# Expert weights of a mixture-of-experts layer: loads of 2 MB with 16 KB per partition, and a contraction order that follows them

## The diff under test

A load now takes two neighbouring units, 2 MB. Partition p gets rows 2p and 2p+1 of 256 rows of gate and up, or rows 4p to 4p+3 of 512 rows of down, one run of 16 KB in memory either way. The pair that falls on the last two slots, which do not lie side by side, is loaded in two halves. A refill waits until both old units are used. So that the contraction still matches, `gather` takes every second column of h2 and `act_transposed` every fourth column of the activation as the stationary operand. In the ring, uT and Bn move to slot 5; the first loads of the experts are regrouped, so that units 4 and 5 come after units 0 and 1.

```diff
@@ -69,12 +69,12 @@
         banks = [ctx.enter_context(nc.psum_tensor(f"bank{i}", [P, 512], F32)) for i in range(8)]
 
 
+        uT = take("ring", 4 * SEQ).rearrange("p (m t) -> p m t", m=4)
+        Bn_flat = take("ring", 2 * 32 * 16)
         E = take("ring", 2 * 32 * P).rearrange("p (r k j) -> p r k j", r=2, k=32)
         masks = take("ring", TT * VW).rearrange("p (t n) -> p t n", t=TT)
         qk_gain = take("ring", QKW)
-        uT = take("ring", 4 * SEQ).rearrange("p (m t) -> p m t", m=4)
         uTr = take("ring", 4 * SEQ).rearrange("p (m t) -> p m t", m=4)
-        Bn_flat = take("ring", 2 * 32 * 16)
         Bn = Bn_flat.rearrange("p (r k c) -> p r k c", r=2, k=32)
         yT = Bn_flat.rearrange("p (m t) -> p m t", m=4)
         assert cursor["ring"] == RING * SLOT
@@ -146,7 +146,9 @@
             "dve_chain wr_ready pool_chain moe_sq moe_std h2_ready x1T_done x1T_low x1T_high partial_done partial_copied logit_done "
             "negmax_ready ex_ready route_ready rank_done wt_done wt_copied counted passes_known rstd2 acc_done summed "
             "out_stored").split()}
-        slot_full = [sem(f"slot_full{i}") for i in range(SLOTS)]
+        slot_full = [sem(f"slot_full{i}") for i in range(PRO)]
+        pair_full = [sem(f"pair_full{i}") for i in range(SLOTS // 2 - 1)]
+        late_full = [sem(f"late_full{i}") for i in range(2)]
         M = {n: sem("moe_" + n) for n in (
             "onehots gathered xT gw_ready swt scatter_w up_gate half_done gmin clipped sigm act_ready act_trans actT "
             "y_low y_high unit_used iota_ready").split()}
@@ -175,7 +177,6 @@
         w_o = a["w_out"][0].rearrange("(k p) n -> p k n", p=P)
         units += [(w_o[:, 2 * i:2 * i + 2, :], 1024) for i in range(4)]
         n_units = len(units)
-        pro_loads = [len(range(s, n_units, PRO)) if s < PRO else 0 for s in range(SLOTS)]
 
         def unit(n):
             cols = units[n][1]
@@ -317,26 +318,38 @@
 
         late_slots = [part(late, 0, SLOT), part(late, SLOT, SLOT), part(XT_flat, 5120, SLOT), part(XT_flat, 0, SLOT)]
 
+        def slot_at(s):
+
+            return ring[:, SLOT * s:SLOT * (s + 2)] if s < RING else late
+
         def slot(q, u):
 
             s = (q * UNITS + u) % SLOTS
             return ring[:, SLOT * s:SLOT * (s + 1)] if s < RING else late_slots[s - RING]
 
+        def landed(q, u):
+
+            s = (q * UNITS + u) % SLOTS
+            return pair_full[s // 2] if s < SLOTS - 2 else late_full[s % 2]
+
         def full(q, u, group):
 
-            s, turn = (q * UNITS + u) % SLOTS, (q * UNITS + u) // SLOTS
-            return slot_full[s], (group * (GROUP * UNITS // SLOTS) + (turn + pro_loads[s] + 1)) * 16
+            turn = (q * UNITS + u) // SLOTS
+            return landed(q, u), (group * (GROUP * UNITS // SLOTS) + turn + 1) * 16
 
         def moe_weights(sp, e, q, u):
 
-            full_now = slot_full[(q * UNITS + u) % SLOTS]
             if u < KT:
-                src = wgu[bass.ds(e, 1), P * u:P * (u + 1), :].rearrange("o p n -> p (o n)")
-                sp.dma_start(slot(q, u), src).then_inc(full_now, 16)
+                src = wgu[bass.ds(e, 1), P * u:P * (u + 2), :].rearrange("o (p i) n -> p (o i n)", i=2)
             else:
-                i = u - KT
-                src = wdn[bass.ds(e, 1), 2 * P * i:2 * P * (i + 1), :].rearrange("o (k p) n -> p (o k) n", p=P)
-                sp.dma_start(slot(q, u).rearrange("p (k n) -> p k n", k=2), src).then_inc(full_now, 16)
+                src = wdn[bass.ds(e, 1), 2 * P * (u - KT):2 * P * (u - KT + 2), :].rearrange("o (p i) n -> p (o i n)", i=4)
+            s = (q * UNITS + u) % SLOTS
+            if s < SLOTS - 2:
+                lo = slot_at(s)
+                sp.dma_start(lo, src).then_inc(landed(q, u), 16)
+            else:
+                for i in range(2):
+                    sp.dma_start(slot(q, u + i), src[:, SLOT * i:SLOT * (i + 1)]).then_inc(landed(q, u + i), 16)
 
         def table(eng, d, link):
 
@@ -433,7 +446,7 @@
 
                     sp.wait_ge(S["rout_even"], NB // 2)
                     sp.wait_ge(S["rout_odd"], NB // 2)
-                    for u in range(PRO, PRO + 4):
+                    for u in range(PRO + 1, PRO + 5, 2):
                         moe_weights(sp, 0, 0, u)
                 load_unit(n)
                 if n == U_OUT:
@@ -455,30 +468,28 @@
                 sp.dma_start(bgu[32 * r:32 * r + 32, :], a["b_gate_up"][0]).then_inc(S["bias_in"], 16)
 
             sp.wait_ge(S["z_ready"], 1)
-            for u in range(PRO + 4, UNITS):
+            moe_weights(sp, 0, 0, UNITS - 2)
+            for u in (2, 0, 4):
+                for s in range(u, min(u + 2, PRO)):
+                    sp.wait_ge(*freed[max(range(s, n_units, PRO))])
                 moe_weights(sp, 0, 0, u)
-            for u in sorted(range(PRO), key=lambda s: max(range(s, n_units, PRO))):
-                sp.wait_ge(*freed[max(range(u, n_units, PRO))])
-                moe_weights(sp, 0, 0, u)
-
-            for u in range(SLOTS - UNITS):
-                if u == 2:
-                    sp.wait_ge(S["xo_done"], 4)
-                if u == 3:
-                    sp.wait_ge(S["partial_done"], 1)
-                moe_weights(sp, 1, 1, u)
+
+            moe_weights(sp, 1, 1, 0)
+            sp.wait_ge(S["xo_done"], 4)
+            sp.wait_ge(S["partial_done"], 1)
+            moe_weights(sp, 1, 1, 2)
 
             def refill(n, e, q, u):
 
-                sp.wait_ge(M["unit_used"], n * UNITS + (u + 1 - SLOTS))
+                sp.wait_ge(M["unit_used"], n * UNITS + (u + 2 - SLOTS))
                 moe_weights(sp, e, q, u)
 
             for q in range(1, GROUP):
-                for u in range(SLOTS - UNITS if q == 1 else 0, UNITS):
+                for u in range(SLOTS - UNITS if q == 1 else 0, UNITS, 2):
                     refill(q, q, q, u)
             with sp.Fori(1, GROUPS) as g:
                 for q in range(GROUP):
-                    for u in range(UNITS):
+                    for u in range(0, UNITS, 2):
                         refill(g * GROUP + q, g * GROUP + q, q, u)
             sp.wait_ge(S["passes_known"], 1)
             fullest = sp.value_load(cnt_int[0:1, 0:1], min_val=0, max_val=SEQ)
@@ -1326,7 +1337,7 @@
 
                 for kt in range(KT):
                     for t in range(TT):
-                        ins = mm(banks[6][:, CAP * kt:CAP * kt + CAP], h2[:, t, P * kt:P * kt + P], G[:, t, :],
+                        ins = mm(banks[6][:, CAP * kt:CAP * kt + CAP], h2[:, t, 2 * P * (kt // 2) + kt % 2:2 * P * (kt // 2 + 1):2], G[:, t, :],
                                  start=t == 0, stop=t == TT - 1)
                 ins.then_inc(M["gathered"], 1)
 
@@ -1362,8 +1373,7 @@
 
                     pe.wait_ge(M["act_ready"], 2 * n + k + 1)
                     for j in range(4):
-                        kt = 4 * k + j
-                        ins = mm(bank[:, CAP * j:CAP * j + CAP], m_act[:, P * kt:P * kt + P], ident[0:CAP, 0:CAP],
+                        ins = mm(bank[:, CAP * j:CAP * j + CAP], m_act[:, 4 * P * k + j:4 * P * (k + 1):4], ident[0:CAP, 0:CAP],
                                  start=True, stop=True)
                     ins.then_inc(M["act_trans"], 1)
```

## The program it belongs to

```python
def _moe(h, w_router, b_router, w_gate_up, b_gate_up, w_down, b_down):
    ...
    def expert_block(args):
        xb, e = args
        gu = xb @ w_gate_up[e] + b_gate_up[e]          # [1024] x [1024, 2048]
        gate, up = gu[:, :D_EXPERT], gu[:, D_EXPERT:]
        gate = jnp.minimum(gate, SWIGLU_LIMIT)
        up = jnp.clip(up, -SWIGLU_LIMIT, SWIGLU_LIMIT)
        act = gate * jax.nn.sigmoid(SWIGLU_ALPHA * gate) * (up + 1.0)
        return act @ w_down[e] + b_down[e]             # [1024] x [1024, 1024]
    ...
```

## The kernel as it stood

| | |
|---|---|
| time, median of three | 1374.74 us |
| span of the profiled execution | 1374.3 us |
| TensorE busy | 1269.0 us, 92% |
| VectorE busy | 538.4 us, 39% |
| HBM read | 438.63 MB |
| DMA share and rate, 900 to 1300 us | 1.02, 418 GB/s |
| chain that ended last, share of TensorE / VectorE / DMA | 72% / 24% / 0% |

### Its profile

How to read it: one execution, slowest core, us unless ns; L and a number is a source line. 1 busy time by engine, 2 the same in 40 slices (tenths; PEclk the granted TensorE clock), 3 DMA queues, 4 the chain that set the end, 5 groups by cost and what they waited for, 6 DMA issues and landing times.

```text
span 1374.3 us, 16592 instructions
## 1 busy us (share of the span) xinstructions
PE 1269.0 (92%) x6293; PEld 644.2 (47%) x6293; DVE 538.4 (39%) x938; ACT 205.9 (15%) x374; POOL 202.5 (15%) x149
## 2 busy tenths in 40 slices
PE   6848569589999999999999999999999999999998
PEld 5413346357754444544444544444454444454443
DVE  5999997863361212322221312222231221322122
ACT  3301122112121111111101111110111111111010
POOL 3986565640020000000000000000000000000000
PEclk9879869899998999999999999999999999999999
DMA  9303101114687999999999999999999999999993
GB/s 286 120 13 123 61 31 62 62 58 189 189 350 270 416 417 418 418 417 416 417 417 417 418 419 416 417 417 418 419 418 418 417 417 417 419 418 418 418 418 145
DMA packets 103124, 440.19 MB, mean 320 GB/s; under 512 B 23024, under 2 KB 24496, under 8 KB 70224
## 3 DMA queue, kind: packets, MB, share of 16 engines
q1 hardware_dynamic: 103088, 439.71, 79.9%
HBM read 438.63 MB, written 1.05 MB: 320 GB/s over the span
## 4 chain that ended last, share of the span: by engine, by line
PE 72%; DVE 24%; issue 2%; ACT 1%; DMA 0%; DVEq 0%; SPq 0%; ACTq 0%
PE bank L1357 31%; PE bank L1404 17%; DVE rest L778 6%; PE bank L1329 5%; PE bank L1336 4%; PE bank L1366 4%; PE bank L1263 2%; DVE rest L979 2%; DVE rest L981 2%; PE bank L1373 1%; PE bank L1218 1%; PE bank L1257 1%; PE bank L1173 1%; DVE rest L385 1%; DVE rest L384 1%
## 5 line engine op out<-in xcount | busy, mean ns | idle before, releaser
L1357 PE MATMUL bank<-ring,rest 128*64 128x512 f32 x1536 | 337.2, 595 | 0.0
L1357 PEld LDWEIGHTS bank<-ring,rest 128*64 128x64 f32 x1536 | 110.0, 137 | 212.6 <-issue 208.5
L510 ACT ACTIVATE rest<-bank 128x512 f32<-128x512 f32 (+3 forms) x245 | 117.1, 501 | 477.8 <-PE bank L1404 222.9
L1404 PE MATMUL bank<-ring,rest 128*64 128x512 f32 x768 | 179.1, 621 | 0.0
L978 DVE TENSOR_SCALAR rest<-bank 64x512 f32<-64x512 f32 x64 | 43.7, 683 | 340.0 <-PE bank L1357 339.0
L1002 DVE COPY rest<-bank 64x512 f32<-64x512 f32 x32 | 21.9, 683 | 333.8 <-PE bank L1404 333.8
L1329 PEld LDWEIGHTS bank<-rest 128*128 128x128 f32 x1056 | 123.6, 196 | 27.1 <-issue 27.1
L1329 PE MATMUL bank<-rest 128*128 128x64 f32 x1056 | 128.2, 281 | 0.7 <-DVE rest L968 0.7
L662 ACT ACTIVATE rest<-rest 64x512 f32<-64x512 f32 x64 | 40.3, 630 | 497.8 <-DVE rest L978 497.8
L1357 PE MATMUL bank<-rest 128*64 128x512 f32 x512 | 112.6, 592 | 0.0
L1404 PEld LDWEIGHTS bank<-ring,rest 128*64 128x64 f32 x768 | 55.0, 143 | 104.9 <-issue 103.0
(11 more groups left out here) (242 smaller groups left out, 1014.9 us busy)
## 6 DMA issues: line engine op xcount, KB each, us to landing
ring<-w_gate_up SPq DMA_DIRECT2D x192, 1024.0 KB, 17.8
ring<-w_down SPq DMA_DIRECT2D x96, 1024.0 KB, 22.4
rest<-w_gate_up SPq DMA_DIRECT2D x64, 1024.0 KB, 18.4
rest<-w_down SPq DMA_DIRECT2D x32, 1024.0 KB, 23.2
ring<-w_in SPq DMA_DIRECT2D x19, 1024.0 KB, 7.4
ring<-w_out SPq DMA_DIRECT2D x4, 1024.0 KB, 5.9
ring<-w_ssm_branch SPq DMA_DIRECT2D x2, 1024.0 KB, 5.9
rest<-x SPq DMA_DIRECT2D x2, 512.0 KB, 3.8
```

Of the source, the lines that this page charges most:

```text
L510: copy = lambda o, i, **k: nc.scalar.activation(o, i, ACT.Copy, **k)
L1357: ins = mm(banks[4 + ch][CAP * half:CAP * half + CAP, :], XeT[:, kt, :], slot(q, kt)[:, D * half + 512 * ch:D * half + 512 * ch + 512], st ...
L1404: ins = mm(banks[7][CAP * half:CAP * half + CAP, :], acT[:, kt, :], w[:, 512 * half:512 * half + 512], start=kt == 0, stop=kt == KT - 1)
```

## On the chip

Change in run time: +6.9%.

The changed kernel takes 1469.7 us (median, 1468.74 to 1473.08) against 1374.5 us in the same rounds: 1.0693 times the time before, 95% interval 1.0676 to 1.071. The profiled execution spans 1466.6 us, 92.3 us more than the one before.

What follows compares the result with a forecast made beforehand. TensorE alone was taken to bound the expert stage, with no wait for loads. All terms were 0 us: 1374.7 + 0, about 1376 us with a little for the coarser start, 8 times in 10 between 1365 and 1402.

Steps and rivals of the forecast that it cites:

- What bounds the stage: Expert stage: TensorE alone sets the end, through its matmuls and VectorE's activation, with no wait for a load.
- Wider lead and coarser loads: 0 us: Expert loads: longer runs widen a lead nothing waits for, 0 us; pairs cost about 2 x 2.4 us of it, 0 us.
- The weight load holds its pace under a stride: 0 us: Strided stationary operands of gather and transposes: weight loads, 61 of 116 ns per gather matmul, keep their pace, 0 us.
- the way to slower: Activation's transposes: stride of four doubles 61 ns, 24 on the chain per pair, 23 us, 1398 us; gather doubled too, 1430 us.
- The clock: Down products: some take 9.51 us instead of 7.02 at a lower clock; a phase shift adds or spares one or two, 2.5 us each.

## Afterwards

### Why the prediction was wrong

It forecast 1376 us, no change, with 1402 us as the upper end; 1469.7 us came out, 95 us more than the 1374.5 us before.

**The main cause.** The changed kernel reads the stationary operand of the activation's transposes with a stride of four float32 values, 16 bytes. With this stride put alone into the kernel before, the loads untouched, it took 1469.35 us, 1.0682 times as long (1.0664 to 1.07). With the new loads kept and both strides taken out it took 1375.02 us, ratio 1.0000 (0.999 to 1.0009) to the kernel before. (Both kernels pair values with the wrong rows of weights; the amount of work is the same.) The loss has two parts. The transposes of the experts took 127.4 instead of 70.7 us, +56.7. The down products behind them, whose instructions did not change, took 277.5 instead of 241.4 us, +36.1, since TensorE's clock was at 1.2 GHz for part of each of the 32; before, it was so in 7. The gather, which collects the rows of an expert and has a stride of two, added 6.3. TensorE's waits for VectorE ahead of the transposes, 3.4 us before, went to nothing and gave back a little.

**What bounds the stage: right.** The prediction said that TensorE alone sets the end of the expert stage. TensorE sets the end and no load is waited for. The loads alone raised the rate from 418 GB/s to between 423 and 425 GB/s and moved the time by nothing.

**"Wider lead and coarser loads: 0 us": right.** The prediction gave faster loads no worth, as nothing waited for them, and took the lead that pairs cost as bearable. With the new loads and no stride, a load of 2 MB landed after 11.5 to 15.5 us, one of 1 MB before after 17.8 to 22.4, and the time stayed the same. But the lead was nearly spent before: when a stride of two happened to leave the clock up more and the kernel took 1366.89 us, its 1 MB loads made TensorE wait, 0.5 us for each of three units in a row. So the loads of 2 MB may have a worth once TensorE is faster; no run puts the two together.

**"The weight load holds its pace under a stride: 0 us": the step that failed.** It had no row behind it. For 16 instructions of the transposes the runs gave 1.93 us contiguous, 2.02 with a stride of two values, 2.94 with three, 3.9 with four. The 128 values of one weight load then lie in 32, 64, 96 and 128 pieces of 16 bytes; the last two cost 1.9 ns a piece (184/96 and 245/128), and the first two stay near the 120 ns that such an instruction takes anyway. The gather doubled in the same way with four, 3.72 to 7.66 us. No stride beyond four was run, so whether the price goes by the pieces touched or by the length of memory spanned stays open. The Trainium skill, in "SBUF — State Buffer", section "Door 1: The DMA port swizzle", says that SBUF has lines of 16 bytes and that at least two hits in a line are needed for full bandwidth; the runs agree, as two values per line cost 5% and one per line about 100%. The same place names 4 fp32 as how far one can stride for free; a stride of four took twice the time and one of three half as much again, and the measurement decides.

**The price of the way to slower: right mechanism, wrong size.** As its strongest way to a slower kernel the prediction did name that a stride of four doubles the weight load, and put 23 us on it (1398 us). First term: it split the 116 ns of such an instruction into 55 for its 64 moving columns and 61 for the weights and doubled only the 61, which makes 177 ns; measured were 239 to 245 ns. The moving columns do not add to the weight load here; they hide behind it, so the whole instruction doubles. This is read from two things: the time grows in proportion to the pieces from a stride of three to one of four, with nothing constant on top, and already in the trace before weight loads were busy for 1.86 of the 1.93 us of 16 contiguous instructions. The prediction also left 8 of the 32 transpose instructions of a pair of experts off the chain, as VectorE's share covered them before; once slow, they were all on it. That is 56.7 us where it had 23.

**The clock: the second term that was missing.** The prediction had slow down products as a matter of chance, one or two more or less at 2.5 us. In the kernel before, the clock was lowered in 7 of the 32. In the changed kernel, with transposes of 3.9 us in front, it was lowered in all 32. It is not the stride that does it: with every transpose done twice from contiguous operands (3.71 us) the kernel took 1467.97 us and the down products 275.9 us, 26 of 32 with a lowered clock, 0.56 in the first 4 us of one. With a stride of three, transposes of 2.94 us, 15 of 32 were slow, 8.71 us against 7.02 where both were looked at, and the kernel took 1415.54 us. With a stride of two, 2.02 us, it was 3 of 32. It need not be the transposes either: with only the gather made longer, by a stride of four (7.66 us), the clock fell within the gather, and the kernel took 1576.42 us. These last four are one run each. The Trainium skill, in "TensorE: Matmul & The Clock Gate", Part 1, says that a gate halves the clock by how busy TensorE has been. The trace agrees that the clock has two levels, 1.2 and 2.4 GHz; but the records show TensorE busy for all of the 3.71 us in front of the fall, so a busy share in the records does not foretell it. What it is in these small products that lets the clock fall was not separated, nor was a mere shift in time, without longer small products, tried by itself.

### What to carry to other kernels

Before a contraction order is changed to suit a load, look at what must then be read with a stride. In this kernel a stationary operand read with one float32 value per 16 bytes doubled each instruction that was bound by its weight load (from 120 to 245 ns in the transposes, from 116 to 239 in the gather); a stride of two values was nearly free, 126 ns (a load of 16 KB per partition over two rows of gate and up needed just that, and only the four rows of down needed four). And a longer stretch of small, weight-bound products is to be priced with what follows it: here an expert lost 56.7/32 = 1.8 us in the transposes and on the mean another 36.1/32 = 1.1 us to the lower clock in the down product behind them.

### What was not expected of the hardware

- The price of the stride follows the pieces of 16 bytes touched: 1.93, 2.02, 2.94 and 3.9 us for 16 weight loads of 128 columns at strides of 1, 2, 3 and 4 values. Larger strides were not run.
- In small float32 products the 64 moving columns hide behind the weight load: 116 ns contiguous, 239 ns with a stride of four in the gather, where a split into weights and columns gave 177.
- Weight loads with a stride of four took nearly the same time at a lowered clock: the gather 7.66 us at a granted clock of 0.67 and at 0.84, the transposes 3.92 us at 0.61 and 3.87 at 1.00. Contiguous transposes took 1.93 us at 1.00 and 3.60 us at 0.50.
- TensorE's clock fell to 1.2 GHz right after 3.7 to 3.9 us of transposes that the records show as 100% busy, contiguous (clock 0.56 in the next 3.9 us) or strided (0.62 in the next 4 us).
- Loads of 2 MB in runs of 16 KB moved 423 to 425 GB/s at a DMA share of 1.00 and 1.01, those of 1 MB in runs of 8 and 4 KB 417 to 418 GB/s at 1.02.
